# Query weights in pieces of two contraction steps, w_x on ScalarE's queue, and the output projection as three fp32r products

**Trace summary.** One profiled execution on the slowest core, in us unless ns is written; L12 is line 12 of the kernel. 1 busy time (PEld: TensorE's weight loads), 2 busy tenths in 40 slices (PEclk: granted clock), 3 DMA queues, 4 the chain that ended last, 5 costly groups with the idle time before them and its releaser, 6 DMA issues.

```text
span 981.7 us, 11987 instructions
## 1 busy us (share of the span) xinstructions
PE 901.9 (92%) x4295; PEld 667.4 (68%) x4295; DVE 556.4 (57%) x948; ACT 436.9 (45%) x710; POOL 310.5 (32%) x182
## 2 busy tenths in 40 slices
PE   4699999999999999999999997899999999999950
PEld 4477677887778777887775557767766776776620
DVE  4537636493447536463344556457757676765527
ACT  1153544425452445335460121475666567566311
POOL 0325253363548452855633103600000000000066
PEclk9899999999999999999999999899999999999985
DMA  9926255365643454337554609479999999999352
GB/s 295 334 97 199 87 188 187 95 174 165 214 147 110 157 198 164 116 91 246 173 193 178 257 1 336 159 272 371 381 387 384 377 391 381 385 382 351 124 183 99
DMA packets 134065, 221.53 MB, mean 226 GB/s; under 512 B 8736, under 2 KB 70516, under 8 KB 133768
## 3 DMA queue, kind: packets, MB, share of 16 engines
q1 hardware_dynamic: 126968, 195.83, 58.1%
q10 hardware_dynamic: 4752, 16.78, 4.3%
q0 software_dynamic: 2304, 8.39, 2.3%
HBM read 206.01 MB, written 23.15 MB: 233 GB/s over the span
## 4 chain that ended last, share of the span: by engine, by line
PE 63%; DVE 12%; issue 10%; POOL 8%; ACT 3%; SPq 3%; DMA 1%; DVEq 0%; POOLq 0%; ACTq 0%
PE bank L901 11%; PE sc_both L875 6%; PE sc_both L873 6%; PE sc_both L874 6%; PE bank L768 6%; PE bank L620 4%; PE bank L622 4%; PE bank L621 4%; DVE arena L1232 2%; POOL arena L1606 2%; DVE best L1230 2%; POOL wlo L1583 2%; PE bank L712 2%; PE bank L741 1%; PE bank L742 1%
## 5 line engine op out<-in xcount | busy, mean ns | idle before, releaser
L1583 POOL TENSOR_TENSOR wlo<-arena,whi 128x1024 fp32r<-128x1024 f32 x64 | 153.6, 2404 | 231.6 <-ACT whi L958 216.8
L620 PE MATMUL bank<-h_hi,whi 128*128 128x512 f32 x448 | 180.0, 402 | 3.1 <-POOL wlo L1583 2.0
L622 PE MATMUL bank<-h_hi,wlo 128*128 128x512 f32 x448 | 174.9, 390 | 0.0
L621 PE MATMUL bank<-h_lo,whi 128*128 128x512 f32 x448 | 174.7, 390 | 0.0
L901 PE MATMUL bank<-arena,bc 128*128 128x512 f32 x256 | 114.3, 600 | 0.8 <-DVE bc L1495 0.8
L1675 POOL DMA_INDIRECT arena<-y_slots,slot_i x8 | 7.7, 957 | 303.4 <-DMA y_slots<-soft 301.5
L620 PEld LDWEIGHTS bank<-h_hi,whi 128*128 128x128 f32 x448 | 84.2, 188 | 24.6 <-issue 6.5
L875 PE MATMUL sc_both<-w_lo,hs_hi 128*128 128x512 f32 x256 | 100.1, 391 | 0.0
L622 PEld LDWEIGHTS bank<-h_hi,wlo 128*128 128x128 f32 x448 | 84.1, 188 | 18.1
L621 PEld LDWEIGHTS bank<-h_lo,whi 128*128 128x128 f32 x448 | 84.3, 188 | 15.8
L1059 ACT ACTIVATE w_hi_u<-arena 128x1024 fp32r<-128x1024 f32 x64 | 62.5, 1048 | 70.9 <-PE sc_both L875 64.0
(11 more groups left out here) (207 smaller groups left out, 1581.7 us busy)
## 6 DMA issues: line engine op xcount, KB each, us to landing
arena<-in_w_exp_gate SPq DMA_DIRECT2D x16, 2048.0 KB, 10.4
arena<-in_w_exp_up SPq DMA_DIRECT2D x16, 2048.0 KB, 10.1
arena<-in_w_exp_down SPq DMA_DIRECT2D x16, 2048.0 KB, 9.9
arena<-in_w_ada SPq DMA_DIRECT2D x48, 512.0 KB, 5.1
arena<-in_w_merge_gate SPq DMA_DIRECT2D x32, 512.0 KB, 3.8
arena<-in_w_in SPq DMA_DIRECT2D x28, 512.0 KB, 4.4
arena<-row_bias SPq DMA_DIRECT2D x16, 640.0 KB, 5.7
x_slots<-in_x SPq DMA_DIRECT2D x16, 512.0 KB, 5.1
```

The lines of the kernel that those rows point to most:

```text
L620: pe.matmul(ps[:], whi[:, slot, k, :], h_hi[:, k, :], start=(k == 0), stop=False)
L621: pe.matmul(ps[:], whi[:, slot, k, :], h_lo[:, k, :], start=False, stop=False)
L622: mm = pe.matmul(ps[:], wlo[:, slot, k, :], h_hi[:, k, :], start=False, stop=(k == KC - 1))
L1583: pool.tensor_tensor(wlo[:, slot], raw[:, slot], whi[:, slot].bitcast(F32), ALU.subtract).then_inc(lo_r, 1)
```

**Starting point.**

| what | value |
|---|---|
| median of 3 runs | 985.7 us (984.85 to 986.93) |
| the profiled execution, its own time | 983.94 us |
| its span in the profile | 981.7 us |
| TensorE busy | 901.9 us, 92% |
| VectorE, ScalarE, GpSimd busy | 556.4, 436.9, 310.5 us |
| 0 to 62 us: TensorE busy, granted clock, DMA share | 39.47 us, 0.89, 0.89 |
| 526 to 591 us: the same | 65.00 us, 1.00, 0.43 |
| 591 to 635 us: the same | 34.28 us, 0.88, 0.73 |
| 635 to 981 us: the same | 307.93 us, 0.95, 0.86 |

**Task.**

```python
ada = (c @ w_ada[l] + b_ada[l])[:, None, :]
sh1, sc1, g1, sh2, sc2, g2 = jnp.split(ada, N_ADA, axis=-1)
h = x * (1.0 + sc1) + sh1
proj = h @ w_in[l]
q, k, v, qi, ki, wi, fl = jnp.split(proj, split_at, axis=-1)
...
for m, o in enumerate((o_a, o_b, o_c, o_d)):
    gate = jax.nn.sigmoid(h @ w_merge_gate[l, m])
    term = gate * (o.reshape(B, S, MIX_WIDTH) @ w_branch[l, m])
    mixed = term if mixed is None else mixed + term
y = mixed @ w_out[l]
x = _layer_norm(DN_ALPHA * x + g1 * y, ln1_g[l], ln1_b[l])
h2 = x * (1.0 + sc2) + sh2
y2 = _grouped_moe(h2, w_router, b_router, w_exp_gate[l], w_exp_up[l], w_exp_down[l])
x = _layer_norm(DN_ALPHA * x + g2 * y2, ln2_g[l], ln2_b[l])
```

**Change tried.** Query weights: each piece now holds two contraction steps of all 512 columns, its loads start as the first adaLN block is read, and TensorE goes by steps instead of by column chunks. The w_x loads are issued by ScalarE. The output projection runs on fp32r parts of mixedT and of w_out; w_out comes in eight pieces, four of them during the last mixer. ScalarE casts the high parts, GpSimd subtracts six low parts and VectorE two; VectorE subtracts the low part of mixedT. The buffers of w_out lie elsewhere, so expert 0's gate and up weights are loaded after the output projection, expert 1's gate weights before it ends, and the loads of ln2 follow those of the experts.

```diff
@@ SyncE, start
             sp.dma_start(tokens[:], x_dram).then_inc(x_in, 16)
-            sp.wait_ge(w_x_zero, 1)
-            for row, off, n in ((0, OFF_KI, DH), (ROW_F, OFF_WI + IH, HPM), (ROW_W, OFF_WI, IH)):
-                sp.dma_start(w_x[:, :, row:row + n], w_in[:, :, off:off + n]).then_inc(qi_in, 16)
-            sp.dma_start(b_f, a["b_forget"].rearrange("o h -> h o")).then_inc(qi_in, 16)
-
-            for i in range(CH0):
-                sp.wait_ge(ada1_s, i + 1)
-                raw_load(i, w_in[:, :, OFF_QI + P * i:OFF_QI + P * i + P])
+
+            def qi_load(u):
+                sp.wait_ge(ada1_s, u + 1)
+                sp.dma_start(raw_qi[:, u], w_in[:, 2 * u:2 * u + 2, OFF_QI:OFF_QI + IH * DH]).then_inc(raw_in[u], 16)
+
+            qi_load(0)
+            qi_load(1)
             sp.wait_ge(ada1_s, KC)
             for i in range(KC // 2):
                 ada1_load(1, i)
+            qi_load(2)
+            qi_load(3)
+            sp.dma_start(b_f, a["b_forget"].rearrange("o h -> h o")).then_inc(qi_in, 16)
...
@@ SyncE, the last mixer's loads and after
+                    if not step and j >= 12:
+                        if j == 12:
+                            sp.wait_ge(bias_r, HPM * MIXERS)
+                        wo_load(j - 12)
...
-            sp.dma_start(w_o[:, 0], w_out[:, :, 0:512]).then_inc(out_in[0], 16)
             sp.wait_ge(logits_r, STEPS * MIXERS)
-            sp.dma_start(w_o[:, 1], w_out[:, :, 512:1024]).then_inc(out_in[1], 16)
+            for u in range(4, KC):
+                wo_load(u)
...
             sp.wait_ge(rows_full, 4)
+            down_load(0, 0)
+            gate_load(1, 1)
+            sp.wait_ge(pj_full, PJ_END + 8)
             gate_load(0, 0)
             up_load(0, 0)
-            down_load(0, 0)
-            sp.wait_ge(pj_full, PJ_END + 8)
-            gate_load(1, 1)
             up_load(1, 1)
             down_load(1, 1)
@@ TensorE
-            for i in range(CH0):
-                if i == CH0 - 1:
-                    ada1_columns(1)
-                qi_product(i, 0)
+            for k in range(3):
+                qi_product(k)
+            ada1_columns(1)
+            qi_product(3)
             for k in (6, 7):
                 turn_x(k)
-            x_product(1).then_inc(pj_full, 1)
-            qi_product(0, 1).then_inc(qi_full, 1)
+            x_product((4,))
+            qi_product(4)
+            x_product((5, 6, 7)).then_inc(pj_full, 1)
+            qi_product(5)
...
             def out_proj(t, half):
-                if t == 0:
-                    pe.wait_ge(out_in[half], 16)
                 ps = take(PJ_END + 2 * t + half)
+                token = slice(t * P, t * P + P)
                 for k in range(KC):
-                    mm = pe.matmul(ps[:], mixedT[:, k, t * P:t * P + P], w_o[:, half, k, :],
-                                   start=(k == 0), stop=(k == KC - 1))
+                    if t == 0:
+                        pe.wait_ge(mix_lo_r, k + 1)
+                        if half and k >= 4:
+                            pe.wait_ge(wo_lo_late, k // 2 - 1)
+                        else:
+                            pe.wait_ge(wo_lo_r, 4 * half + k // 2 + 1)
+                    w_hi, w_lo = wo_hi[2 * half + k // 4][:, k // 2 % 2, k % 2, :], wo_lo[half][:, k // 2, k % 2, :]
+                    pe.matmul(ps[:], mix_hi[:, k, token], w_hi, start=(k == 0), stop=False)
+                    pe.matmul(ps[:], mix_lo[:, k, token], w_hi, start=False, stop=False)
+                    mm = pe.matmul(ps[:], mix_hi[:, k, token], w_lo, start=False, stop=(k == KC - 1))
                 mm.then_inc(pj_full, 1)
@@ ScalarE, first instructions and the last mixer
+            act.wait_ge(w_x_zero, 1)
+            for row, off, n in ((0, OFF_KI, DH), (ROW_F, OFF_WI + IH, HPM), (ROW_W, OFF_WI, IH)):
+                act.dma_start(w_x[:, :, row:row + n], w_in[:, :, off:off + n]).then_inc(w_x_in, 16)
...
+                        if last and q >= 6:
+                            wo_high(q - 6)
                 gate_out(KC - 1)
-                if not last:
+                if last:
+                    wo_high(2)
+                    wo_high(3)
+                else:
                     high(at + CHN, CHN)
...
+                if last:
+                    for c in range(KC):
+                        act.wait_ge(mixed_r, KC * (MIXERS - 2) + c + 1)
+                        act.activation(mix_hi[:, c, :], mixedT[:, c, :], ACT.Copy).then_inc(mix_hi_r, 1)
+                        if c % 2:
+                            wo_high(4 + c // 2)
@@ VectorE
+            def mix_lower(c):
+                dve.wait_ge(mix_hi_r, c + 1)
+                dve.tensor_tensor(mix_lo[:, c, :], mixedT[:, c, :], mix_hi[:, c, :].bitcast(F32), ALU.subtract).then_inc(mix_lo_r, 1)
...
+                    if n == MIXERS - 1 and c >= 2:
+                        mix_lower(c - 2)
...
+            for u in (6, 7):
+                dve.wait_ge(wo_hi_r, u + 1)
+                dve.tensor_tensor(wo_lo[1][:, u - 4], wo_raw[1][:, u - 4], wo_hi[u // 2][:, u % 2].bitcast(F32),
+                                  ALU.subtract).then_inc(wo_lo_late, 1)
             rows_in(0)
@@ GpSimd
+                    if indexer and j >= 14:
+                        wo_lower(j - 14)
...
             mixer(3, indexer=True)
+            for u in range(2, 6):
+                wo_lower(u)
```

More of the change, by code:

```diff
@@ L106, in build @@
         raw = part(0, 16).rearrange("p (s k n) -> p s k n", s=RING, k=KC)
+        raw_qi = part(0, 16).rearrange("p (u k n) -> p u k n", u=RING, k=2)
         wlo = nc.alloc_sbuf_tensor_at("wlo", [P, RING, KC, P], F32R, offset=arena_at)
@@ L123, in build @@
                   for at, kb in ((0, 16), (16, 16))]
-        w_o = part(16, 32).rearrange("p (s k n) -> p s k n", s=2, k=KC)
         exp_w = [part(48, 48), part(0, 48)]
@@ L154, in build @@
         qiT = bcf[:, 4096:6144].rearrange("p (c n) -> p c n", c=4)
+        kiT_at = -(-nc.sbuf_base // 32) * 32
         kiT = sb("kiT", [P, S])
@@ L164, in build @@
                  nc.alloc_sbuf_tensor_at("hs_lo1", [P, KC, P], F32R, offset=bc_at)]
-        qi_hi = [nc.alloc_sbuf_tensor_at(f"qi_hi{i}", [P, KC, P], F32R,
+        qi_hi = [nc.alloc_sbuf_tensor_at(f"qi_hi{i}", [P, 2, 512], F32R,
                                          offset=mask_at + 4096 * i if i < 3 else arena_at + 52 * 1024) for i in range(CH0)]
-        qi_lo = [nc.alloc_sbuf_tensor_at(f"qi_lo{i}", [P, KC, P], F32R, offset=bc_at + 4096 * i) for i in range(CH0)]
+        qi_lo = [nc.alloc_sbuf_tensor_at(f"qi_lo{i}", [P, 2, 512], F32R, offset=bc_at + 4096 * i) for i in range(CH0)]
+        wo_at = [kiT_at, arena_at + 32 * 1024]
+        wo_raw = [nc.alloc_sbuf_tensor_at(f"wo_raw{s}", [P, 4, 2, 512], F32, offset=wo_at[s]) for s in range(2)]
+        wo_lo = [nc.alloc_sbuf_tensor_at(f"wo_lo{s}", [P, 4, 2, 512], F32R, offset=wo_at[s]) for s in range(2)]
+        wo_hi_at = [bc_at + 16 * 1024, arena_at + 24 * 1024, arena_at + 16 * 1024, arena_at + 72 * 1024]
+        wo_hi = [nc.alloc_sbuf_tensor_at(f"wo_hi{i}", [P, 2, 2, 512], F32R, offset=wo_hi_at[i]) for i in range(4)]
+        mix_lo = nc.alloc_sbuf_tensor_at("mix_lo", [P, KC, S], F32R, offset=mixed_at)
+        mix_hi = h_lo
         sel_silu = room[:, 3072:3584]
@@ L234, in build @@
         w_x_zero = sem("w_x_zero")
+        w_x_in = sem("w_x_in")
         ki_in = sem("ki_in")
@@ L244, in build @@
         ada_in = [sem("ada_in0"), sem("ada_in1")]
-        out_in = [sem("out_in0"), sem("out_in1")]
+        wo_in = [sem(f"wo_in{u}") for u in range(KC)]
+        wo_hi_r = sem("wo_hi_r")
+        wo_lo_r = sem("wo_lo_r")
+        wo_lo_late = sem("wo_lo_late")
+        mix_hi_r = sem("mix_hi_r")
+        mix_lo_r = sem("mix_lo_r")
+        ln2_in = sem("ln2_in")
         qi_in = sem("qi_in")
@@ L415, in _, with wo_load @@
             sp.wait_ge(forget_out, 16 * ST)
+            def wo_load(u):
+                half, pair = divmod(u, 4)
+                sp.dma_start(wo_raw[half][:, pair], w_out[:, 2 * pair:2 * pair + 2, 512 * half:512 * half + 512])\
+                  .then_inc(wo_in[u], 16)
             def done_with(j):
@@ L464, in _ @@
             sp.wait_ge(ada2_s, KC * MIXERS)
-            sp.dma_start(w_o[:, 0], w_out[:, :, 0:512]).then_inc(out_in[0], 16)
             sp.wait_ge(logits_r, STEPS * MIXERS)
-            sp.dma_start(w_o[:, 1], w_out[:, :, 512:1024]).then_inc(out_in[1], 16)
+            for u in range(4, KC):
+                wo_load(u)
             sp.wait_ge(pj_full, PJ_END)
-            for row, (name, off) in enumerate((("ln1_g", 0), ("ln1_b", 0), ("ln2_g", 0), ("ln2_b", 0))):
-                sp.dma_start(bc[:, 2 + row], a[name][0, off:off + D].partition_broadcast(P)).then_inc(post_in, 16)
+            for row, name in enumerate(("ln1_g", "ln1_b")):
+                sp.dma_start(bc[:, 2 + row], a[name][0].partition_broadcast(P)).then_inc(post_in, 16)
```

(69 more changed lines are left out.)

**Predicted.** The prediction took the start's wait for adaLN weights and TensorE's fp32 out projection as lying on the path that sets the end; 6 + 7 = 13 us took 985.7 to about 973 us, range 967 to 981.

**After the run.** Change in run time: +0.41%.

The changed kernel takes 988.32 us (median of 9 runs) against 984.85 us of the kernel before, also 9 runs: ratio 1.0041, 95% interval 1.003 to 1.0052. It is slower by 3.5 to 4 us; 973 us had been forecast. The profiled execution spans 986.0 us after 981.7.

What follows compares the result with a forecast made beforehand.

Steps and rivals of the forecast that it cites:

- The second adaLN block is reached near 28 us, minus 6 us, handed on to the end: At the start, w_x on ScalarE's queue lets VectorE reach the block near 28 instead of 33.82 us, through all of mixer 0.
- An out projection half takes 5.5 instead of 6.87 us: Output projection on TensorE: 24 fp32r passes of 0.23 us replace 16 fp32 passes per run, 11 us less for eight.
- GpSimd's splits let the first tile's second half gain little, and the extra splits cost about 1 us in the last mixer: GpSimd splits four weight pieces, about 2.4 us each, after 525.5 us; extra VectorE and ScalarE splits cost about 1 us.
- the forecast 549 us: After the last mixer, the first residual starts at 539.65 us regardless; with its chain the first transposes wait near 549 us.
- The first routing choice on VectorE keeps 1 to 1.5 us: At the output projection's end, the first routing choice precedes the last residual on VectorE, keeping back 1 to 1.5 us.
- The later expert loads have 40 us of room: Expert weights loaded later than before still have 40 us of room before the first expert product.
- It could end slower if TensorE fell to the lower clock through most of the projection and w_x ate the start's gain: Slower case: waits for split pieces halve TensorE's speed, w_x beside first adaLN weights cancels the start's gain; about 1000 us, slower 4%.
- The forecast of 13 us: Whole kernel: 6 us from the start plus 7 us from the output projection, 985.7 to about 973 us.

**Why the prediction was wrong.**

**The main cause.** The time rose because the change lays GpSimd's subtractions beside VectorE's work on the critical path, and the two engines keep each other waiting while they run. Two places show it, each with a run. At the output projection eight small VectorE operations took 8.04 instead of 1.66 us beside four GpSimd subtractions of w_out pieces; TensorE stood 4.00 us for them and restarted at the lower clock. With these four subtractions given to VectorE, though it had more work there, the kernel took 982.06 us, 6.3 us less than the changed one. At the start, VectorE's seven sums over adaLN weights took 13.40 instead of 9.61 us beside two GpSimd subtractions of query weights; with these two merely held back until the sums were done it took 984.18 us, 4.1 us less. A third loss of another kind, more expert loads queued ahead of the scatter that lays the tokens out by expert, is worth 3.1 us: with 5 MB of them held back until it was done the kernel took 985.5 us. Without all three it takes 975.41 us, 12.9 us less than the changed kernel, ratio 0.991 to the kernel before.

The Trainium skill, page "SBUF — State Buffer", section "Who interferes with whom", says that a VectorE instruction with two inputs in SBUF contends with a GpSimd instruction that reads SBUF, as one in a two-port mode does, that a `tensor_scalar` can be in such a mode, and that the loser fully blocks for the whole instruction. The traces agree: single ones of the eight small operations, which are of the `tensor_scalar` kind, took up to 2419 ns instead of 281, the length of a GpSimd subtraction (2.4 us); in which mode they ran is not in the trace. The section says further that an operation with at most one SBUF input and outside those modes doesn't contend. The traces agree here too: VectorE's gate products, one input in PSUM, took 0.68 us beside GpSimd's sums, while subtractions with both inputs in SBUF took 0.68 to 1.78 us beside the same sums.

Point by point:

- *The second adaLN block is reached near 28 us, minus 6 us, handed on to the end.* This step failed. The wait of 7.09 us for the block went away, but VectorE was there only at 30.67 us and through at 47.06 instead of 46.52 us. Three things ate the 7.09 us. The first block's sums ended 1.84 us later: its first load was in use at 8.93 instead of 7.69 us, with w_x now issued beside it, and two query pieces were issued beside the later ones; no run separates the two. Two VectorE operations just ahead of the second block took 3.44 instead of 1.29 us beside GpSimd. And the seven sums took 3.8 us longer. With this part of the change alone on the old kernel the time was that of before, 983.8 against 984.38 us. The kernel before had put GpSimd's subtractions into VectorE's wait; the wait was partly a place for them.
- *An out projection half takes 5.5 instead of 6.87 us.* Right: one token tile went from 16.40 to 13.64 us.
- *GpSimd's splits let the first tile's second half gain little, and the extra splits cost about 1 us in the last mixer.* This step failed in size and in kind. GpSimd's 10 us were counted only as a wait for its own results. TensorE never waited for a w_out piece of GpSimd's there; it waited 4.00 us for VectorE's small operations, held up by GpSimd. And the last mixer cost 3.2 us more instead of 1: its sums ended 3.8 us later, 0.7 of it inherited, since VectorE's new subtractions lie beside them (the last five sums took 1.68 us each instead of 1.34). No run takes this collision away, so its share is read from the trace only. The first tile was turned (its first transposes began) at 558.09 instead of the forecast 549 us, and the saved passes of the tiles behind it only paid that back: the residual's end came 2.2 us later instead of 7 us plus the start's 6 us earlier.
- *The first routing choice on VectorE keeps 1 to 1.5 us.* Right: the last residual's second half started 1.1 us after TensorE's last product (591.7 and 592.81 us).
- *The later expert loads have 40 us of room.* True of the weights, and the wrong question. Nobody waited for them, but they filled the DMA engines when the scatter needed them: its last rows took 11.7 instead of 5.5 us. With two of these loads and the layer norm rows held back they took 5.24 us.
- *It could end slower if TensorE fell to the lower clock through most of the projection and w_x ate the start's gain.* The clock did fall, but for the first tile alone (a mean of 0.75 over 526 to 546 us, 1.00 from 560 us on), and whatever slowed the first block was 1.84 us, the smaller part of the start's loss.

The forecast of 13 us was too high even for the change with its three losses taken out: that kernel gains 8.9 us on the one before. The trace of that kernel (a run of 976.86 us) shows where the rest stays. Its column sums of the second adaLN block start 3.7 us earlier than before the change (42.87 against 46.58 us), not 6. And the last mixer still ends 3.2 us slower where 1 us had been allowed: its last sum comes at 525.64 us, as late as before the change (525.53 us). The last residual's second half comes 8.3 us earlier (583.03 against 591.34 us), but the first expert product only 6.6 us (628.38 against 634.94). The saved passes are real, 1.4 us a half; that what was laid beside them would cost nothing was the error.

**What to carry to other kernels.**

Before moving work to GpSimd, or VectorE's work in time, lay the two timelines over each other. Where VectorE reads two operands from SBUF, or runs a train of small `tensor_scalar` operations, count the overlap as serial. An idle gap of VectorE may be hosting GpSimd's work; closing it was worth nothing here until that work had a new place, here by a wait on GpSimd. For every load that is moved, ask also which short transfer comes behind it in the queues.

**What the runs showed of the hardware that was not expected.**

- A VectorE operation of 281 ns took up to 2419 ns beside GpSimd, and GpSimd lost too: two subtractions of 4.66 us took 6.27 us beside VectorE's sums over adaLN weights.
- The three small w_x loads (304 KB) held SyncE for 13.56 us when issued behind 6 MB of others; issued by ScalarE at the very start, all three took 2.52 us:

```profile
1.70 2.52 ACTq L983 DMA_DIRECT2D soft<-in_w_in  x3
```
